# A hybrid layer's kernel: gathers of the next expert pair moved ahead of the down projection, and another order of the work behind the scan

**Profile.** The page is one execution under the profiler, slowest core; times in us unless marked ns, Lnnn a source line. Parts: engine busy times, 40 slices in busy tenths (PEclk is TensorE's granted clock), DMA queues, the critical chain, the costliest instruction groups (busy, mean ns, idle before and its releaser), DMA issues.

```text
span 1170.3 us, 13741 instructions
## 1 busy us (share of the span) xinstructions
PE 1091.4 (93%) x5463; PEld 543.3 (46%) x5463; DVE 367.3 (31%) x554; ACT 200.8 (17%) x289; POOL 118.3 (10%) x85
## 2 busy tenths in 40 slices
PE   6999988899999999999999999999999999998987
PEld 5999977643433333333333333333333333334342
DVE  5998995503021212121212121221212121212122
ACT  4537453301010101010101010101010101010101
POOL 3446566200000000000000000000000000000000
PEclk9999998899999999999999999999999999999998
DMA  9665559579999999999999999999999999999992
GB/s 270 222 211 180 168 193 386 235 298 422 426 427 428 428 427 427 430 427 430 428 428 428 428 428 429 430 427 430 428 429 429 428 428 430 427 430 428 427 424 91
DMA packets 56975, 441.48 MB, mean 377 GB/s; under 512 B 6384, under 2 KB 29036, under 8 KB 31788
## 3 DMA queue, kind: packets, MB, share of 16 engines
q1 hardware_dynamic: 53852, 436.80, 90.4%
q0 software_dynamic: 464, 3.69, 0.8%
q10 hardware_dynamic: 2624, 0.50, 0.3%
HBM read 439.90 MB, written 1.06 MB: 377 GB/s over the span
## 4 chain that ended last, share of the span: by engine, by line
PE 81%; DVE 13%; issue 2%; DMA 1%; ACT 1%; POOL 1%; DVEq 0%; POOLq 0%; SPq 0%; ACTq 0%
PE ps L1522 59%; PE ps L1515 6%; PE ps L1612 5%; DVE work L1207 2%; DVE work L1205 2%; PE ps L1394 2%; DVE work L1176 2%; DVE wlo L889 2%; PE ps L1574 2%; PE ps L1296 1%; PE ps L1289 1%; PE ps L1290 1%; PE ps L1429 1%; PE ps L1433 1%; PE ps L1430 1%
## 5 line engine op out<-in xcount | busy, mean ns | idle before, releaser
L1522 PE MATMUL ps<-ring,work 128*64 128x512 f32 x3056 | 690.2, 605 | 21.5 <-DVE work L1176 21.5
L1522 PEld LDWEIGHTS ps<-ring,work 128*64 128x64 f32 x3056 | 224.2, 140 | 442.5 <-issue 417.9
L1216 DVE TENSOR_TENSOR work<-work,ps 128x512 f32<-128x512 f32 x64 | 44.1, 689 | 279.0 <-PE ps L1612 279.0
L1176 DVE TENSOR_TENSOR work<-ps,n 128x256 f32<-128x256 f32 (+1 forms) x48 | 24.7, 514 | 302.8 <-PE ps L1515 302.8
L821 ACT ACTIVATE work<-work 128x512 f32<-128x512 f32 x32 | 20.2, 632 | 549.9 <-DVE work L1196 548.4
L549 POOL TENSOR_SCALAR small<-small 128x1 f32<-128x1 f32 x6 | 2.5, 421 | 940.9 <-ACT work L851 937.9
L1289 PE MATMUL ps<-xg_hi,whi 128*128 128x256 f32 x352 | 87.2, 286 | 0.5 <-ACT whi L672 0.5
L560 POOL TENSOR_TENSOR wlo<-work,whi 128x1024 fp32r<-128x1024 f32 x30 | 79.3, 2645 | 76.2 <-ACT whi L672 76.0
L1290 PE MATMUL ps<-xg_lo,whi 128*128 128x256 f32 x352 | 86.3, 283 | 0.0
L1515 PEld LDWEIGHTS ps<-work 128*128 128x128 f32 x520 | 65.7, 198 | 32.7 <-issue 32.7
L1515 PE MATMUL ps<-work 128*128 128x128 f32 x520 | 75.2, 293 | 0.7 <-DVE work L1168 0.7
(11 more groups left out here) (207 smaller groups left out, 637.1 us busy)
## 6 DMA issues: line engine op xcount, KB each, us to landing
ring<-in_w_gate_up SPq DMA_DIRECT2D x127, 2048.0 KB, 18.8
ring<-in_w_down SPq DMA_DIRECT2D x62, 2048.0 KB, 17.4
work<-in_w_in SPq DMA_DIRECT2D x22, 1024.0 KB, 5.4
work<-in_w_out SPq DMA_DIRECT2D x8, 1024.0 KB, 5.0
ring<-in_w_down SPq DMA_DIRECT2D x4, 1024.0 KB, 22.5
ring<-acum_scratch POOLq DMA_DIRECT2D x1, 2048.0 KB, 7.6
work<-in_w_gate_up SPq DMA_DIRECT2D x1, 2048.0 KB, 18.9
work<-in_x SPq DMA_DIRECT2D x2, 512.0 KB, 4.3
```

The lines of the kernel that those rows point to most:

```text
L1176: dve.tensor_tensor(xsel[:, ks, :], ps[:, 4:6, :].rearrange("p b (k j) -> p (b k) j", j=P)[:, ks, :], spread(n2[:, ks], 2, P), ALU.mult)\
L1216: ins = dve.tensor_tensor(h[:, t, cols], h[:, t, cols], ps[:, ADD_BANKS[n], :], ALU.add)
L1522: mm = pe.matmul(ps[a * 64:a * 64 + 64, bank, :], lhs[:, a * 64:a * 64 + 64], w[a], start=first, stop=last, skip_group_check=True)
```

**Timings so far.**

| what | value |
|---|---|
| time, median of 3 | 1172.18 us (1171.42 to 1172.4) |
| the profiled execution's own time | 1172.01 us |
| its span in the profile | 1170.3 us |
| TensorE busy | 1091.4 us, 93% |
| VectorE, ScalarE, GpSimd busy | 31%, 17%, 10% |
| weights and inputs read | 439.9 MB, 377 GB/s over the span |
| chain that ended last | TensorE 81%, VectorE 13% |

**Computes.**

```python
D_MODEL, SEQ, N_EXPERTS, TOP_K, EXPERT_FF = 1024, 256, 32, 4, 1024
# layer: h = h + mixer(rms_norm(h)); h = h + moe(rms_norm(h)); rms_norm(h)
def mixer_block(xn, w_in, ...):
    proj = xn @ w_in
    z, xbc, dt_raw, g_b, g_c, u = jnp.split(proj, PROJ_SPLITS, axis=-1)
    ...
    y_ssd = gated_group_rms_norm(y.reshape(b, s, D_SSD), z, ssd_norm_w, N_GROUPS)
    v = causal_depthwise_conv(g_c * u, sc_conv_w)
    y_sc = rms_norm(g_b * v, sc_norm_w)
    return jnp.concatenate([y_ssd, y_sc], axis=-1) @ w_out

    # moe, for each expert e over its tokens tok with their gates g
        xb = xf[tok]
        gu = xb @ w_gate_up[e] + b_gate_up[e]
        gate, up = gu[:, :EXPERT_FF], gu[:, EXPERT_FF:]
        gate = jnp.minimum(gate, SWIGLU_LIMIT)
        up = jnp.clip(up, -SWIGLU_LIMIT, SWIGLU_LIMIT)
        hid = (up + 1.0) * (gate * jax.nn.sigmoid(SWIGLU_ALPHA * gate))
        out = hid @ w_down[e] + b_down[e]
        y[tok] += out * g
```

**Change tried.** In the expert loop the gathers of the next pair (parts of 2, 4 and 2 of its eight tiles, in PSUM banks 4 and 5) stand behind the last gate/up step: two parts ahead of the down projection's bias, the third behind the transposes of hid. xsel has two buffers. VectorE takes what was gathered behind the making of hid. In the first item parts two and three still stand behind steps 0 and 1.

Behind the scan ScalarE makes the eight scaled copies first and the squares after them, in two operations; VectorE, not GpSimd, sums the squares; VectorE splits block LAST + 2 between the fourth and the fifth xg_lo tile; GpSimd takes a block's low half ahead of the biases' low parts; the matmuls that sum the squares stand one block later. Chunks 2 and 3 are loaded when the scan's products are done and chunk 4 soon after, while chunk 1 comes behind w_out's block 6.

```diff
@@ -235,7 +235,7 @@
         bgu = work[:, 10240:12288]
         bdn = work[:, 16384:17408]
         wr = work[:, 17408:17664].rearrange("p (k n) -> p k n", k=KD)
-        xsel = work[:, 0:1024].rearrange("p (k j) -> p k j", k=KD)
+        xsel = [work[:, c:c + 1024].rearrange("p (k j) -> p k j", k=KD) for c in (0, 12288)]
         gate = work[:, 1024:2048]
         up = work[:, 2048:3072]
         hid = work[:, 3072:4096]
@@ -383,7 +384,8 @@
         out_ready = sem("out_ready")
 
         CONSTS = 7
-        GATHER_PARTS = (slice(0, 2), slice(2, 4), slice(4, KD))
+        GATHER_PARTS = (slice(0, 2), slice(2, 6), slice(6, KD))
+        STEP_PARTS = (1, 2, 2, 3)
         ADD_BANKS = (2, 3, 6, 7)
         ROW_LOADS = 7
         LAST = A_BLOCKS + 4 * B_TURNS
@@ -407,6 +409,10 @@
 
         BIAS_PIECES = [(raw, parts_, slice(c, c + 512)) for raw, parts_, n in
                        ((bdn, bdn_parts, D), (bgu, bgu_parts, 2 * FF)) for c in range(0, n, 512)]
+
+        def gathered(n):
+
+            return (ps[:, 4, 0:2 * P], ps[:, 5, 0:4 * P], ps[:, 4, 2 * P:4 * P])[n]
 
         block = ctx.enter_context(nc.Block())
 
@@ -498,19 +504,20 @@
             for i in range(6):
                 w_out_block(i)
             sp.wait_ge(y_ps, 4)
+            load_chunk(0, 2)
+            load_chunk(0, 3)
             sp.wait_ge(sc_scaled, 2 * B_TURNS)
+            sp.wait_ge(sc_lo_ready, 2 * B_TURNS)
             sp.wait_ge(sc_summed, B_TURNS)
-            sp.wait_ge(g_ready, 4)
-            load_chunk(0, 1)
+            load_chunk(0, 4)
             sp.wait_ge(g_lo_ready, 4)
-            sp.wait_ge(g_scaled, 2 * KD)
+            sp.wait_ge(g_scaled, KD)
+            sp.wait_ge(g_squared, GROUPS)
             for n in range(2):
                 sp.dma_start(bgu[n * E:n * E + E, :], b_gate_up).then_inc(bgu_loaded, 16)
-            load_chunk(0, 2)
             w_out_block(6)
-            load_chunk(0, 3)
+            load_chunk(0, 1)
             w_out_block(7)
-            load_chunk(0, 4)
             sp.wait_ge(ms_ps, 1)
             load_chunk(0, FREE_AFTER_SUMS)
             sp.wait_ge(mix_ps, 4)
@@ -607,35 +614,25 @@
             pool.wait_ge(moe_params, 80)
             pool.tensor_tensor(wr, wr, spread(n2[:, :], 2, E), ALU.mult).then_inc(wr_ready, 1)
 
-            for g in range(GROUPS):
-                pool.wait_ge(g_scaled, 8 * (g + 1))
-                chain.step(pool.tensor_tensor(sq_ssd[:, 4 * g:4 * g + 2, :], sq_ssd[:, 4 * g:4 * g + 2, :],
-                                              sq_ssd[:, 4 * g + 2:4 * g + 4, :], ALU.add))
-                pool.tensor_tensor(sq_ssd[:, 4 * g, :], sq_ssd[:, 4 * g, :], sq_ssd[:, 4 * g + 1, :], ALU.add)\
-                    .then_inc(g_summed, 1)
             def bias_lo(n):
 
                 raw, parts_, cols = BIAS_PIECES[n]
                 pool.wait_ge(bias_hi_ready, 2 * n + 2)
 
-                pool.wait_ge(lo_pool, LAST + 3 + n)
-                if n == 2:
-                    pool.wait_ge(mix_rstd_ready, 1)
+                pool.wait_ge(lo_pool, min(LAST + 4 + n, BLOCKS))
                 pool.tensor_tensor(parts_[E:2 * E, cols], raw[E:2 * E, cols], bias_hi[E:2 * E, :].bitcast(F32),
                                    ALU.subtract).then_inc(bias_parts_ready, 1)
                 pool.wait_ge(bias_parts_ready, n + 1)
 
-            for n, b in enumerate(range(LAST + 2, LAST + 5)):
+            for b in range(LAST + 2, BLOCKS):
                 split_lo(b % WSLOTS, 2 * b + 2)
-                if n < 2:
-                    bias_lo(n)
-
-            pool.wait_ge(ms_ready, 2)
-            pool.tensor_tensor(mix_rstd, mix_ms, power, ALU.pow).then_inc(mix_rstd_ready, 1)
-            bias_lo(2)
-            for b in range(LAST + 5, BLOCKS):
-                split_lo(b % WSLOTS, 2 * b + 2)
-                bias_lo(b - LAST - 2)
+                if b > LAST + 2:
+                    bias_lo(b - LAST - 3)
+                if b == LAST + 3:
+                    pool.wait_ge(ms_ready, 2)
+                    pool.tensor_tensor(mix_rstd, mix_ms, power, ALU.pow).then_inc(mix_rstd_ready, 1)
+                    pool.wait_ge(mix_rstd_ready, 1)
+            bias_lo(len(BIAS_PIECES) - 1)
 
             for n, t in enumerate((1, 0)):
                 pool.wait_ge(sumsq2_ready, 2 * n + 2)
@@ -778,12 +775,16 @@
 
 
             for q in range(KD):
+                if q == 6:
+                    split_hi(LAST + 2)
                 act.wait_ge(g_ready, q // 2 + 1)
                 act.activation(xg_hi[:, q, :], xs[:, q, :], ACT.Copy,
                                scale=chan[:, R_SN + q:R_SN + q + 1]).then_inc(g_scaled, 1)
-                act.activation(sq_ssd[:, q, :], xs[:, q, :], ACT.Square).then_inc(g_scaled, 1)
-            for n, b in enumerate(range(LAST + 2, BLOCKS)):
-                split_hi(b)
+            for g in range(GROUPS):
+                act.activation(sq_ssd[:, 4 * g:4 * g + 4, :], xs[:, 4 * g:4 * g + 4, :], ACT.Square)\
+                    .then_inc(g_squared, 1)
+
+            def bias_hi_part(n):
                 raw, parts_, cols = BIAS_PIECES[n]
                 if n == 0:
                     act.wait_ge(moe_params, 80)
@@ -793,6 +794,11 @@
                     act.wait_ge(bias_parts_ready, n)
                 act.activation(parts_[0:E, cols], raw[0:E, cols], ACT.Copy).then_inc(bias_hi_ready, 1)
                 act.activation(bias_hi[E:2 * E, :], raw[E:2 * E, cols], ACT.Copy).then_inc(bias_hi_ready, 1)
+
+            for b in range(LAST + 3, BLOCKS):
+                split_hi(b)
+                bias_hi_part(b - LAST - 3)
+            bias_hi_part(len(BIAS_PIECES) - 1)
 
 
             for n, t in enumerate((1, 0)):
@@ -1068,13 +1074,20 @@
 
 
             for n in range(KD):
-                dve.wait_ge(g_scaled, 2 * n + 1)
+                if n == 4:
+                    split_lo(LAST + 2)
+                dve.wait_ge(g_scaled, n + 1)
                 ins = dve.scalar_tensor_tensor(out=xg_lo[:, n, :], in0=xs[:, n, :],
                                                scalar=chan[:, R_SN + n:R_SN + n + 1],
                                                in1=xg_hi[:, n, :].bitcast(F32), op0=ALU.mult, op1=ALU.subtract)
                 if n % 2:
                     ins.then_inc(g_lo_ready, 1)
-            split_lo(LAST + 2)
+            for g in range(GROUPS):
+                dve.wait_ge(g_squared, g + 1)
+                chain.step(dve.tensor_tensor(sq_ssd[:, 4 * g:4 * g + 2, :], sq_ssd[:, 4 * g:4 * g + 2, :],
+                                             sq_ssd[:, 4 * g + 2:4 * g + 4, :], ALU.add))
+                dve.tensor_tensor(sq_ssd[:, 4 * g, :], sq_ssd[:, 4 * g, :], sq_ssd[:, 4 * g + 1, :], ALU.add)\
+                    .then_inc(g_summed, 1)
             split_lo(LAST + 3)
 
             def add_group(g, bank0, quarters=range(4)):
@@ -1088,13 +1101,12 @@
                                                   in1=h[:, t, cols], op0=ALU.mult, op1=ALU.add),
                          mix_taken, 4 * g + n + 1)
 
-            split_lo(LAST + 4)
-
             dve.wait_ge(ms_ps, 1)
             dve.tensor_scalar(mix_ms[:, 0:TT], ps[:, 4, 0:TT], 1.0 / D, EPS, ALU.mult, ALU.add)\
                 .then_inc(ms_ready, 1)
             dve.tensor_scalar(mix_ms[:, TT:3 * TT], ps[:, 4, TT:3 * TT], 1.0 / 512, EPS, ALU.mult, ALU.add)\
                 .then_inc(ms_ready, 1)
+            split_lo(LAST + 4)
             dve.wait_ge(mix_rstd_ready, 1)
             add_group(0, 0)
             split_lo(LAST + 5)
@@ -1169,19 +1181,17 @@
                                        spread(posm3[:, :, ds(p * 2, 2)], 3, SLOTS), ALU.is_equal),
                      sel_ready, g + 1)
 
-            def take_gathered(tiles, n, ks):
-
-
-                dve.wait_ge(gather_ps, tiles + (n + 1))
-                dve.tensor_tensor(xsel[:, ks, :],
-                                  ps[:, 4:6, :].rearrange("p b (k j) -> p (b k) j", j=P)[:, ks, :],
-                                  spread(n2[:, ks], 2, P), ALU.mult)\
-                    .then_inc(xsel_ready, 1)
-
-            def item(i, g, p, rnd):
+            def take_gathered(g, buffer):
+
+                for n, ks in enumerate(GATHER_PARTS):
+                    dve.wait_ge(gather_ps, g * 3 + (n + 1))
+                    dve.tensor_tensor(xsel[buffer][:, ks, :],
+                                      gathered(n).rearrange("p (k j) -> p k j", j=P),
+                                      spread(n2[:, ks], 2, P), ALU.mult)\
+                        .then_inc(xsel_ready, 1)
+
+            def item(i, g, p, u, rnd):
                 moe.turn(i, ITEM_STEPS)
-                for n, ks in enumerate(GATHER_PARTS):
-                    take_gathered(i * 2 + g, n, ks)
                 build_sel(g + 1, p + 1, rnd)
 
                 slots = iota[:, ds(rnd * SLOTS, SLOTS)]
@@ -1207,6 +1217,7 @@
                     sent(dve.scalar_tensor_tensor(out=hid[:, half], in0=up[:, half], scalar=1.0,
```

(55 more changed lines are left out.)

**After the run.** Run time stayed within half a per cent, down by 0.41%.

| | before | after |
|---|---|---|
| time, median of 6 each | 1171.94 us | 1167.21 us (1163.53 to 1168.3) |
| ratio, 95% interval | | 0.9959 [0.9949, 0.9968] |
| the profiled execution, time / span | 1172.01 / 1170.3 us | 1163.53 / 1161.8 us |
| first matmul of the experts | 231.5 us | 225.2 us |
| last 2.1 MB of weights landed, about | 1145 us | 1139 us |

The kernel is 0.41% faster (0.32 to 0.51%), 4.7 us. The profiled execution of after is the fastest of its six, so its trace shows 8.5 us of difference where the medians show 4.7.

The account below looks back on a forecast made before the run. The prediction took the weight loads, 58.8 us a pair at 428 GB/s, to bound the expert loop. Shift 3.8 plus end slack 4.4 less longer path 3.2 gave 5 us: 1167.3 us, range 1163.5 to 1170.6.

Parts of the forecast that it names:

- TensorE idles 6 us behind the scan and then gets half clock; removing that brings the experts 4 to 5 us earlier.: Output projection behind the scan: TensorE idle 173 to 179 us, then clock 0.50 for 5 us; first expert 4 to 5 us earlier.
- The cause is VectorE's split standing behind eight tiles.: Output projection: VectorE splits block two only after eight xg_lo tiles (8.25 us); behind four, it starts near 174, not 179.
- TensorE waits 2 to 3 us at the block behind it.: Output projection, block three: four more tiles and about 2 us of square sums precede its split; TensorE waits 2 to 3 us.
- The loads shift by 3.8 us.: Expert weight loads: shift about 4 us, less 1 us for the longer gather inside the first item; 3.8 in the sum.
- The loop's removed waits are worth almost nothing, since the loads take 58.8 us a pair of experts.: Expert loop: four waits per pair, near 3.2 us of 58.1, go; hardly any of 51 us gained, TensorE then awaits weights.
- Slack at the end 4.4 us, longer path between up and down products 3.2 us, net 1.2.: End of expert loop: gate/up chunks land near 1126, step starts near 1130; gathers lengthen up-to-down path from 4.5 to nearly 8.
- Rival: waits for weights lower TensorE's clock.: Expert loop: weight waits lower the clock, last pair partly at half speed, 1176 us; no own chance given, slower overall 0.08.

**Why the prediction was right in its number, and wrong in one cause.**

Main cause of the outcome: the additions of the squares left GpSimd. The output projection behind the scan takes its weights in eight blocks, and VectorE and GpSimd each make half of a block's low part (its split). In the kernel before, GpSimd added up the squares of the scan's output and then made its half of the third block's split, while VectorE ran operations with two inputs from SBUF: first the eight low parts of the scan's output (the xg_lo tiles), then its own half of the split. TensorE got its third block 6 us late and then ran 5 us at half clock. Moving only those additions to VectorE made the kernel before 3.6 us faster (2.2 to 4.9; 1168.17 us). With the additions given back to GpSimd, the changed kernel took 1170.65 us instead of 1167.21, and its first expert matmul came as late behind the first tile as before, 64.1 us. Everything behind the scan together, without the new loop, gives 7.2 us by the ratio (5.2 to 9.1; 1165.63 against 1172.26 us); the new expert loop alone gives 1.9 us (0.7 to 3.0; 1170.80 us).

- **TensorE idles 6 us behind the scan and then gets half clock; removing that brings the experts 4 to 5 us earlier.** Right in kind, sized too low: from VectorE's first xg_lo tile to the first expert matmul it was 64.1 us before and 57.0 to 58.8 us with the changes behind the scan, 5.3 to 7.1 us less.
- **The cause is VectorE's split standing behind eight tiles.** This step failed. With the split put back behind all eight tiles the changed kernel took 1164.28 us, no slower. The prediction took the 8.25 us of the eight tiles as their cost; they cost 0.48 us each, 3.3 us together, and the rest was time in which VectorE stood still beside GpSimd: 1.9 us beside GpSimd's additions (tiles of 0.85, 1.51 and 0.96 us between 167.4 and 171.6 us), and 3.1 us beside GpSimd's split and the bias operation that followed (2.57 and 1.48 us). VectorE's own split behind the tiles was stretched too, from 1.2 to 3.4 us, beside GpSimd's next one. With only the additions moved, VectorE is done with the tiles before GpSimd's split begins. The single durations, 0.47 to 2.57 us for the same operation on the same shape, had been in the trace.
- **What the other parts behind the scan give is open.** The reordering of ScalarE and of GpSimd's work for the biases was not tried alone. From the first tile to the first expert matmul it is 59.2 us with only the additions moved and 57.0 to 58.8 with all parts, so in the traces at most 2.2 us are left for them; by the times it is 3.6 us (2.2 to 4.9) against 7.2 (5.2 to 9.1), so they give something, which the traces show only in part. Without the additions moved they brought the experts no earlier (64.1 us).
- **TensorE waits 2 to 3 us at the block behind it.** Smaller: in the profile after, it waits 1.15 us there, for the sums of the squares.
- **The loads shift by 3.8 us.** The prediction's own words, about 4 us less 1, give 3. In the profile the last weights landed near 1139 us instead of 1145, 6 us earlier.
- **The loop's removed waits are worth almost nothing, since the loads take 58.8 us a pair of experts.** Right. TensorE's own time for a pair fell from 58.1 to 52.25 us, seen when only three quarters of the weights were loaded: the kernel before then took 1173.29 us and the changed one 1080.31. With all weights the pair takes 58.7 us, and TensorE waits 55.4 us for weights in 940. The term was sized too low, at 3.2 us a pair instead of 5.8. The marked waits are 3.1 us of it. Another 0.9 us is the down products behind them: in the kernel before they took 14.87 us at a granted clock of 0.93, in the changed one 13.95 at 1.00. The rest lies in the short products between the steps. It did not matter, as hardly any of it could be had.
- **Slack at the end 4.4 us, longer path between up and down products 3.2 us, net 1.2.** Near in its net (1.9 us by the run of the loop alone), wrong in its parts: that path grew by 1.5 us (4.5 to 6.0), as the transposes no longer wait for VectorE behind the moved gathers. From the first expert matmul to the end it is 938.8 us before and 936.6 after; but the kernel with the old loop and only the part behind the scan changed also has 936.6 in its profile, so single profiles do not settle 2 us here.
- **Rival: waits for weights lower TensorE's clock.** It does happen: behind a wait of 2.75 us in the last pair a step took 8.78 us instead of 7.09, at a granted clock of 0.82. It cost nothing: in the kernel with the new loop alone the same step ran at full speed behind the same wait, and the next step then waited 2.77 us instead of 1.01.

That the forecast of 1167.3 us met the measured 1167.21 so closely is in part luck. Its two terms were 3.8 and 1.2 us; measured alone, the two parts give 7.2 and 1.9 us by the ratios, about 9 together, but the changed kernel only 4.7 (3.7 to 6.0). The changed kernel with the split put back is 7.9 us below before (5.3 to 10.6), and with the early chunks undone 5.6 (3.5 to 7.7). Whether the median of the changed kernel is a little high or the whole costs something that these parts do not is left open. One thing that differs between executions is a drop of TensorE's clock near 180 us, worth about 1.8 us (below); the profiled execution of the changed kernel, the fastest of its six, did not have it. That it makes up the gap is not shown.

**What to carry to other kernels.**

Before an order is changed, look at the single durations of the operations that make the delay: where the same operation on the same shape takes 0.47 and 2.57 us, as VectorE's did here, look at what the neighbouring engine runs at that moment; here the cure was to move the neighbour's work. Where loads take 58.8 us a pair and the engine 58.1, the engine sets the time and yet hardly anything is to be had from it. Loading only three quarters, with the old and with the new loop, showed in two executions which of the two set the pace and how large the hidden gain was. What could still be gained here was an earlier first load and a shorter path behind the last one.

**What the runs showed of the hardware.**

VectorE's operations with both inputs in SBUF stood still beside GpSimd's. In the changed kernel, two of VectorE's additions of squares, then GpSimd's split in the same stretch:

```profile
175.48 2.50 DVE L1089 TENSOR_TENSOR ring<-ring 128x256 f32<-128x256 f32 x1
...
179.71 0.42 DVE L1089 TENSOR_TENSOR ring<-ring 128x256 f32<-128x256 f32 x1
```
```profile
174.70 2.99 POOL L567 TENSOR_TENSOR wlo<-work,whi 128x1024 fp32r<-128x1024 f32 x1 [2.87 <-ACT whi L669]
```

The same addition takes 2.50 us while GpSimd's split runs and 0.42 us when it does not. An operation of VectorE with one input from PSUM was not slowed: none of the twelve additions into h (128x512) in the kernel before took more than 0.752 us, those at 193.2 us with GpSimd's operation at 193.4 us beside them included. The Trainium skill, page "SBUF — State Buffer", section "SBUF: two separate sides", says that VectorE and GpSimd share one pair of ports, locked by one of them for a whole instruction, and that a VectorE operation with two SBUF inputs needs it when GpSimd's operation reads SBUF; these rows agree.

In the changed kernel the loads ran at 428 GB/s from 290 to 1100 us, and at 426 or more in each fortieth of that stretch. The Trainium skill, page "DMA: Bandwidth & Descriptors", section "Where 436 GB/s comes from", gives 435 GB/s as the ceiling of the ports on the SBUF side; by that, this trace is at 98% of it.

A wait of about 1.2 us and some small products near 180 us left the granted clock at 1.00 in one execution of the same code behind the scan, and at 0.85 and then 0.68 in another (the part behind the scan alone):

```profile
179.00:184.00 5.00, 3.81 (x20) 3.06 (x19) 4.43 (x6) 3.15 (x4) 2.01 (x2) 0.85 0.98 257
184.00:187.00 3.00, 3.00 (x10) 2.36 (x10) 0.75 (x1) 0.00 (x0) 2.92 (x2) 0.68 1.10 445
```

There the experts started 58.8 us behind the first xg_lo tile, against 57.0 us. The changed kernel with the first chunks in the old order had the drop too (0.66 from 179 to 184 us) and 59.0 us; with VectorE's split put back TensorE did not wait near 180 us, the clock stayed at 1.00, and it was 57.1 us. So a drop of the clock that comes in some executions and not in others goes with about 1.8 us here, more than a third of the gain that was measured.
